# The residual matmul of attention scores contracted over 64 rows instead of 128 zero-padded rows

**Profile.** The page is one execution under the profiler, slowest core; times in us unless marked ns, Lnnn a source line. Parts: engine busy times, 40 slices in busy tenths (PEclk is TensorE's granted clock), DMA queues, the critical chain, the costliest instruction groups (busy, mean ns, idle before and its releaser), DMA issues.

```text
span 2393.9 us, 33515 instructions
## 1 busy us (share of the span) xinstructions
PE 2261.1 (94%) x12618; PEld 1971.0 (82%) x12618; DVE 1744.8 (73%) x1423; ACT 1435.5 (60%) x1318; POOL 375.0 (16%) x269
## 2 busy tenths in 40 slices
PE   8998888999899199999999999999999999999998
PEld 8998788999887188888878878878888887888886
DVE  3222666777543688888888878888888888888886
ACT  5211666555532177677667666766766766777674
POOL 0020766555000300000010010000001001000000
PEclk9999999999999599999999999999999999999999
DMA  6222120000121779999998998998999999899993
GB/s 187 60 52 37 32 78 1 2 0 1 59 100 71 307 275 400 354 384 370 356 399 345 354 390 326 406 356 329 400 352 375 364 353 404 339 365 388 353 392 114
DMA packets 165965, 612.27 MB, mean 256 GB/s; under 512 B 36440, under 2 KB 45784, under 8 KB 165848
## 3 DMA queue, kind: packets, MB, share of 16 engines
q1 hardware_dynamic: 161240, 593.77, 64.7%
q0 software_dynamic: 4608, 16.78, 2.7%
HBM read 593.73 MB, written 20.68 MB: 257 GB/s over the span
## 4 chain that ended last, share of the span: by engine, by line
PE 61%; DVE 4%; ACT 2%; issue 1%; DMA 0%; POOL 0%; DVEq 0%; POOLq 0%; ACTq 0%
PE e_acc L1390 58%; DVE e_wl L1310 2%; ACT e_wh L1239 2%; PE e_turn L1351 2%; PE e_turn L1344 1%; DVE e_idxs L1262 0%; DVE e_vals L1261 0%; DVE squares L1263 0%; DMA squares<-hn,e_idx 0%; PE e_turn L1330 0%; POOL out L1204 0%; DVE squares L1301 0%; DVE e_xl L1281 0%; ACT e_xh L1252 0%; DVE squares L1274 0%
## 5 line engine op out<-in xcount | busy, mean ns | idle before, releaser
L1310 DVE TENSOR_TENSOR e_wl<-e_raw,e_wh 128x2816 fp32r<-128x2816 f32 (+1 forms) x429 | 1180.0, 2762 | 231.5 <-ACT e_wh L1239 228.7
L1239 ACT CAST e_wh<-e_raw 128x2816 fp32r<-128x2816 f32 (+1 forms) x432 | 989.7, 2298 | 316.2 <-PE e_acc L1390 306.0
L1390 PE MATMUL e_acc<-e_wh,e_xh 128*128 128x512 f32 (+1 forms) x1536 | 419.5, 381 | 18.7 <-issue 13.5
L1390 PE MATMUL e_acc<-e_wl,e_xh 128*128 128x512 f32 (+1 forms) x1536 | 413.8, 378 | 0.0
L1390 PE MATMUL e_acc<-e_wh,e_xl 128*128 128x512 f32 (+1 forms) x1536 | 411.2, 376 | 0.0
L1390 PEld LDWEIGHTS e_acc<-e_wh,e_xh 128*128 128x128 f32 x1536 | 276.9, 189 | 71.4 <-issue 18.2
L1390 PEld LDWEIGHTS e_acc<-e_wh,e_xl 128*128 128x128 f32 x1536 | 283.9, 189 | 46.4
L1390 PEld LDWEIGHTS e_acc<-e_wl,e_xh 128*128 128x128 f32 x1536 | 283.6, 189 | 45.9
L1204 POOL DMA_INDIRECT out<-squares,e_idx x16 | 55.9, 3495 | 1335.5 <-DVE squares L1301 1335.5
L1390 PE MATMUL e_acc<-e_wh,e_hh 128*128 128x512 f32 x704 | 224.7, 400 | 3.8 <-PE e_turn L1344 3.4
L1390 PE MATMUL e_acc<-e_wl,e_hh 128*128 128x512 f32 x704 | 218.0, 391 | 0.0
(11 more groups left out here) (145 smaller groups left out, 2504.3 us busy)
## 6 DMA issues: line engine op xcount, KB each, us to landing
e_raw<-in_w_gate SPq DMA_DIRECT2D x128, 1408.0 KB, 9.7
e_raw<-in_w_up SPq DMA_DIRECT2D x128, 1408.0 KB, 10.5
e_raw<-in_w_down SPq DMA_DIRECT2D x176, 1024.0 KB, 5.9
p_w<-in_w_in SPq DMA_DIRECT2D x9, 1024.0 KB, 6.1
p_x<-in_x SPq DMA_DIRECT2D x8, 512.0 KB, 3.7
m_wo<-in_w_out SPq DMA_DIRECT2D x8, 512.0 KB, 6.6
proj<-in_x SPq DMA_DIRECT2D x8, 512.0 KB, 7.7
out<-proj SPq DMA_DIRECT2D x8, 512.0 KB, 2.6
```

The costliest lines, as they stand in the source:

```text
L1239: nc.scalar.copy(slot(wh[m % SPLIT], n_of(m)), slot(raw[m % RING], n_of(m))).then_inc(hi_ok, 1)
L1310: nc.vector.tensor_tensor(slot(wl[m % SPLIT], n_of(m)), slot(raw[m % RING], n_of(m)), slot(wh[m % SPLIT], n_of(m)).bitcast(F32), ALU.subtr ...
L1390: ins = nc.tensor.matmul(a[:, c, 0:cw], x[:, kt, :], w[m % SPLIT][:, base + c0:base + c0 + cw], start=(start and s == 0), stop=(stop and s ...
```

**Starting point.**

| | before |
|---|---|
| median of 3 runs | 2404.42 us (2395.71 to 2404.78) |
| the profiled execution, its own time | 2395.71 us |
| its span | 2393.9 us |
| mean granted clock of TensorE | 0.977 |
| TensorE busy in the whole span | 2261.1 us (94%) |
| TensorE busy in 285 to 460 us (NA heads) | 160.12 of 175 us, granted clock 0.99 |
| TensorE busy in 460 to 700 us (GQ heads and the start of the next stage) | 233.18 of 240 us, granted clock 0.98 |
| VectorE and ScalarE busy in 460 to 700 us | 149.14 and 119.62 us |

**Reference program.**

```python
def one_row(r):          # neighbourhood attention, "NA"
    ...
    s = jnp.einsum('bwhd,bwnhd->bhwn', q_r, k_nb).astype(jnp.float32) * scale
    ...
    p = jax.nn.softmax(s + bias[None].astype(jnp.float32), axis=-1).astype(v.dtype)
    return jnp.einsum('bhwn,bwnhd->bwhd', p, v_nb)
...
def block(qi):           # grouped-query attention, "GQ"
    s = jnp.einsum('bqkgd,bskd->bkgqs', qi, k).astype(jnp.float32) * scale
    p = jax.nn.softmax(s, axis=-1).astype(v.dtype)
    return jnp.einsum('bkgqs,bskd->bqkgd', p, v)
```

**Change tried.**

`k2` loses its upper 64 partitions, and the zeros that were written there, with the semaphore that announced them. The second matmul of each score then contracts over partitions 0 to 63 of `q1` and `k2` alone. The first matmul, the output columns and the number of instructions in the loop stay as they were.

```diff
-        k2 = [sb(f"a_k2{b}", [P, S], F32R) for b in range(2)]
+        k2 = [sb(f"a_k2{b}", [HD, S], F32R) for b in range(2)]
...
-        hi_ok, qk_split, k2_zero = sem("a_hi_ok"), sem("a_qk_split"), sem("a_k2_zero")
+        hi_ok, qk_split = sem("a_hi_ok"), sem("a_qk_split")
...
                     nc.tensor.matmul(out, q1[b][:, q], k1[b][:, cols], start=True, stop=False)
-                    ins = nc.tensor.matmul(out, q1[b][:, q], k2[b][:, cols], start=False, stop=True)
+                    ins = nc.tensor.matmul(out, q1[b][0:HD, q], k2[b][:, cols], start=False, stop=True)
...
-            pe.wait_ge(k2_zero, 1)
...
-                nc.vector.tensor_tensor(k2[b][0:HD, c], flat[HD:P, :], k1[b][HD:P, c].bitcast(F32), ALU.subtract).then_inc(qk_split, 1)
+                nc.vector.tensor_tensor(k2[b][:, c], flat[HD:P, :], k1[b][HD:P, c].bitcast(F32), ALU.subtract).then_inc(qk_split, 1)
...
-            for b in range(2):
-                ins = nc.vector.memset(k2[b][HD:P, :].bitcast(F32), 0.0)
-            ins.then_inc(k2_zero, 1)
```

**After the run.** The edit cost 2.8% of the run time.

The changed kernel takes 2463.9 us in the median (2462.61 to 2464.15 in the runs compared) against 2400.07 us before (four runs now): a ratio of 1.0275, with a 95% interval of 1.0232 to 1.032. It is slower by 64 us. One run of the changed kernel, at a mean clock of 0.954, took 2513.82 us and is left out of the comparison. In 26 further executions it took 2455.86 to 2484.58 us at mean clocks of 0.966 to 0.979; nine of them, at 0.972 or less, took 2473 us or more.

The account below looks back on a forecast made before the run. The prediction took TensorE to bound attention, with nothing gained in the loop and 0.4 us saved at the start: 2404.4 less 0.4 gives 2404 us, range 2393 to 2456 us.

Parts of the forecast that it names:

- TensorE as the bound: In attention TensorE is busy 233 of 240 us, so any change in score matmul cost reaches the end almost in full.
- Halving the rows saves nothing in the stream: In the score loop, a 512-column matmul keeps costing 0.23 us; no column or instruction goes away, so no gain.
- The weight load keeps its place under the matmul ahead: In the score loop, the 0.19 us weight load stays hidden under the preceding matmul; the loop gains nothing.
- the cost of row changes: Rival at the 224 score matmuls: 64/128-row changes empty the array, up to 0.16 us each, 72 us; four chances in ten.
- a matmul with only 16 weight columns: Trace hint against the rival: a full matmul follows it 0.02 us later without a gap, though columns change, not rows.
- The start: At attention's start, without the zero fills, VectorE's first split and the first score begin about 0.4 us earlier.

**Why the prediction was wrong.**

**The main cause.** The time rose from 2400.07 to 2463.9 us because TensorE pays for each change between 64 and 128 contracted rows. The residual score matmul with 64 rows stands between matmuls of 128 rows, and each change between 64 and 128 rows makes the next matmul start up to 0.43 us after the one before it instead of 0.23 to 0.24 us: 0.19 us a change in the mean over the tiles, with either number first, and for 512 and 320 columns alike. There are 448 such changes, two around each of 224 matmuls. In the grouped-query heads TensorE waited 0.3 us in all before the change and not at all after it, and there four changes a tile lengthened the work from 228.1 to 275.8 us, which is 47.7 of the 64 us. When the same matmuls were put in the order 128, 128, 64, 64, the part took 251.4 us, half of the loss for half of the changes, while the same order with 128 rows everywhere left it at 228.2 us. With all score matmuls at 64 rows, twice as many of them but still two changes a tile, it took 251.2 us. With 96 rows in place of 64 it took 228.7 us. So neither the order, nor the 64-row matmul itself, nor the difference between 96 and 128 rows costs the time; the change between 64 and 128 does.

**TensorE as the bound: right in the grouped-query heads, half right in the neighbourhood heads.** The forecast held that what a score matmul costs reaches the end almost in full. Of the 448 x 0.19 = 85 us, 64 us arrived, three quarters. The grouped-query heads passed on all of theirs (256 changes, 49 us by this price, 47.7 us measured). The neighbourhood heads had 192 changes, worth 36 us by the same price, and grew by 18.4 us. TensorE's waits for copied probabilities shrank from 19.5 to 4.7 us, nearly all of it there, and that covers 15 of the 18 us that did not arrive; the other 3 us were not traced.

**Halving the rows saves nothing in the stream: right.** The forecast held that it takes away no column and no instruction. With 64 rows in all score matmuls, the 64-row ones that followed each other started 0.23 to 0.24 us apart for 512 columns, as with 128 rows.

**The weight load keeps its place under the matmul ahead, so that the loop neither gains nor loses: wrong, and this is the step that failed.** Loads take as long as before (183 against 192 ns), but at a change their records begin 0.24 us after the previous load ended, with no wait shown, and together with their own matmul. The next matmul then starts about 0.19 us later than it would, 448 times. The forecast put this term at nothing, expected 2404 us, and 2463.9 us were measured. The Trainium skill, TensorEngine Tiling (Array Packing), Key Properties, says that changing the tiling mode drains TensorE. If a matmul of 64 rows counts as such a mode, the trace agrees, with its 0.19 us a change and with no cost where 96 rows meet 128.

**The evidence against it was misjudged.** The forecast gave the cost of row changes four chances in ten, leaning on one row: a matmul with only 16 weight columns, followed by a full one after 0.02 us. That row changes the number of weight columns and keeps 128 rows, so it said nothing about rows. The size worked out for that outcome was 0.39 - 0.23 = 0.16 us a change, 72 us and 2476 us in all. The price was too low (0.19 us, or 85 us for all changes), and the 21 us that did not arrive, most of them under waits, were left out. These two errors went against each other, so that the 72 us came near the measured 64 us in part by luck. The 2476 us lie 12 us above the measured time: 8 us by this cost, and 4 us because the kernel before took 2400.07 us in this comparison and 2404.42 us in the forecast. The range ended at 2456 us, below what that sum gave and below the 2463.9 us.

**The start: right, and small.** The forecast gave the first split and the first score 0.4 us. Without the two fills of 0.91 us VectorE's first split no longer waited behind them, and TensorE's wait for it ahead of the first score fell from 4.99 to 4.54 us, by 0.45 us. The first score began 0.81 us earlier, but 0.37 us of that was there already when attention began, ahead of anything that the change touches.

**What stays open.** Whether the 0.19 us is the emptying of the array, or the weight load that can't be taken ahead past a change, was not told apart; the two come together in every row here. Nor was it settled why three of the four runs with the order 128, 128, 64, 64 had a mean clock of 0.966 or less, and only two of 30 with 128, 64, 128, 64.

**What to carry to other kernels.**

On a TensorE-bound stream, count how often neighbouring matmuls change between 64 and 128 contracted rows before trimming zero padding: here each change cost 0.19 us, nearly as much as the 0.23 us that a 512-column matmul takes in the stream, while the zeros cost two fills, some 0.4 us once. If a part has to use 64 rows, put those matmuls next to each other, since the cost goes by changes and not by matmuls. And weigh a hint from the trace by whether it varies the same thing as the change does.

**What the runs showed of the hardware that was not expected.**

A matmul over 64 partitions between matmuls over 128 costs time on both of its sides (0.19 us each in the mean), and one over 96 partitions costs none: the grouped-query heads took 275.8, 228.7 and 228.1 us with 64, 96 and 128 rows in the residual matmul.

The granted clock differed between kernels whose TensorE was about equally busy. With 96 rows in place of 128 in one matmul of each pair the stream had the same spacing, but in 340 to 400 us of the profiled execution the clock was 0.79 where the kernel before had 0.97, with TensorE busy for 54.57 and 53.26 of 60 us, and the median rose by 0.5% (0.3 to 0.65%). With 64 rows in all score matmuls the mean clock in 240 to 340 us was 0.54, close to the lower level of 1.2 GHz, though TensorE was busy 99.33 of 100 us (matmuls last longer at the lower clock, which raises this share), and the neighbourhood heads took 222.8 us from first to last maximum instead of 163.3 us; this is a single run. The same program in two executions (order 128, 128, 64, 64) took 2427.22 us at a mean clock of 0.98 and 2454.67 us at 0.966. In the grouped-query heads, where TensorE hardly waits, all kernels were at 1.00 from 465 to 630 us.

It would be easy to read from this that rows of zeros help to hold the clock, but that is not shown. The changed kernel has fewer rows in use than the one with 96, and in the profiled executions it was granted 1.00 where that one had 0.79. Within attention the lower clocks all fell in the neighbourhood heads; what brings them down there is open.

The Trainium skill, TensorE: Matmul & The Clock Gate, section The mechanism (in Part 3), says that a weight load overlaps with a matmul in flight only when the row group differs, and elsewhere in the same section that a load into the background weight buffer is pulled ahead too. Here the measurement decides, against the first and not against the second: loads into the same 64 rows, and into the same 128 rows, began 0.22 to 0.23 us before their matmul, while the one ahead of it was running.
